# Moving the precomputation of one weight group's block sums from the projections into the feed-forward stage, and one norm's column sums a step earlier

**Profiler page.** One profiled execution on the slowest core, in us unless ns is written; L12 is line 12 of the kernel. 1 busy time (PEld: TensorE's weight loads), 2 busy tenths in 40 slices (PEclk: granted clock), 3 DMA queues, 4 the chain that ended last, 5 costly groups with the idle time before them and its releaser, 6 DMA issues.

```text
span 1399.9 us, 25826 instructions
## 1 busy us (share of the span) xinstructions
PE 1364.9 (97%) x10477; PEld 1330.2 (95%) x10477; DVE 1032.1 (74%) x1407; ACT 743.8 (53%) x1063; POOL 307.1 (22%) x252
## 2 busy tenths in 40 slices
PE   7999999999999999999989999999999999999997
PEld 7899999999899999979989999999999999999997
DVE  5729999887533555633788788888998888798884
ACT  7662244439522443422557565663857657584673
POOL 5736495224433212104510100000000000000000
PEclk9999999999999999999999999999999999999998
DMA  9958599473396844496556867769685555566642
GB/s 347 272 178 236 119 184 251 134 167 107 137 296 198 257 142 93 120 367 210 158 191 219 239 192 212 222 208 295 205 320 174 182 181 180 188 189 212 197 157 62
DMA packets 143125, 279.87 MB, mean 200 GB/s; under 512 B 16856, under 2 KB 33560, under 8 KB 141472
## 3 DMA queue, kind: packets, MB, share of 16 engines
q1 hardware_dynamic: 123104, 240.97, 53.3%
q0 software_dynamic: 17088, 33.56, 13.9%
q10 hardware_dynamic: 2816, 3.70, 0.8%
HBM read 260.07 MB, written 85.22 MB: 247 GB/s over the span
## 4 chain that ended last, share of the span: by engine, by line
PE 73%; DVE 11%; ACT 5%; DMA 4%; POOL 3%; issue 3%; SPq 1%; DVEq 0%; ACTq 0%; POOLq 0%
PE ps L2301 34%; PE ps L1730 6%; PE ps L1843 6%; PE m L2301 6%; DVE ps L2515 6%; PE ps L2137 6%; PE ps L2242 3%; PE m L1811 2%; PE ps L2171 1%; PE ps L2090 1%; PE m L2050 1%; POOL w_split L927 1%; PE ps L2359 1%; PE ps L2150 1%; DMA w_more<-in_wt 1%
## 5 line engine op out<-in xcount | busy, mean ns | idle before, releaser
L927 POOL TENSOR_TENSOR w_split<-w_raw,w_split 128x512 fp32r<-128x512 f32 x114 | 162.7, 1490 | 373.9 <-ACT w_split L1047 373.8
L1843 PE MATMUL ps<-a_op,w_split 128*128 128x344 f32 x1440 | 232.8, 322 | 0.0
L1843 PEld LDWEIGHTS ps<-a_op,w_split 128*128 128x128 f32 x1440 | 226.7, 188 | 0.4
L1555 ACT ACTIVATE comb_a<-raw_a 128x1024 fp32r<-128x1024 f32 x148 | 154.1, 1053 | 117.5 <-DMA raw_a<-in_wt 63.1
L2301 PE MATMUL ps<-d_op,comb_a 128*128 128x258 f32 x1512 | 192.2, 284 | 2.7 <-ACT p L1570 2.0
L2301 PE MATMUL ps<-u_op,comb_a 128*128 128x258 f32 x1512 | 189.4, 283 | 4.7 <-DVE u_op L2924 1.4
L2301 PEld LDWEIGHTS ps<-d_op,comb_a 128*128 128x128 f32 x1512 | 186.1, 189 | 4.6 <-issue 3.5
L2301 PEld LDWEIGHTS ps<-u_op,comb_a 128*128 128x128 f32 x1512 | 184.5, 189 | 6.2 <-issue 2.8
L2933 DVE TENSOR_TENSOR comb_a<-raw_a,comb_a 128x1024 fp32r<-128x1024 f32 x148 | 179.7, 1219 | 1.9 <-ACT comb_a L1555 1.9
L2515 DVE SCALAR_TENSOR_TENSOR ps<-conv_in,par,ps 128x1024 f32<-128x1024 f32 x103 | 133.0, 1291 | 3.3
L1730 PE MATMUL ps<-a_op,w_split 128*128 128x344 f32 x576 | 91.6, 321 | 0.0
(11 more groups left out here) (372 smaller groups left out, 2345.8 us busy)
## 6 DMA issues: line engine op xcount, KB each, us to landing
raw_a<-sums SPq DMA_DIRECT2D x167, 256.0 KB, 3.1
raw_a<-in_wt SPq DMA_DIRECT2D x129, 256.0 KB, 3.1
w_raw<-in_wt SPq DMA_DIRECT2D x59, 512.0 KB, 5.0
sums<-in_wt POOLq DMA_DIRECT2D x28, 1024.0 KB, 12.1
sums<-in_wt SPq DMA_DIRECT2D x14, 1024.0 KB, 9.0
sums<-sums SPq DMA_DIRECT2D x14, 1024.0 KB, 7.9
raw_c<-sums SPq DMA_DIRECT2D x43, 256.0 KB, 3.5
raw_b<-sums SPq DMA_DIRECT2D x42, 256.0 KB, 3.0
```

The lines of the kernel that those rows point to most:

```text
L927: gp.tensor_tensor(split(t, slot)[:, 1, part, :], src, split(t, slot)[:, 0, part, :].bitcast(F32), ALU.subtract).then_inc(w_low_done, 1)
L1555: act.activation(pair_of(j)[0][:, 0:n_, 0], pair_of(j)[1][:, 0:n_, 1], ACT.Copy).then_inc(comb_high, 1)
L1843: last = pe.matmul(PS[0][:, b, 0:CB], w_split[:, p % 2, wp, k, :], a_op[:, k, xp, b * CB:(b + 1) * CB], start=(k == 0 and j == 0), stop=(k ...
```

**Starting point.**

| what | value |
|---|---|
| time, median of 3 runs | 1403.49 us (1401.67 to 1407.13) |
| time of the profiled execution | 1401.67 us |
| span of the profiled execution | 1399.9 us |
| TensorE busy | 1364.9 us, 97% |
| VectorE busy | 1032.1 us, 74% |
| ScalarE busy | 743.8 us, 53% |
| GpSimd busy | 307.1 us, 22% |
| share of the feed-forward matmuls' line in the chain that ended last | 34% (ps) and 6% (m) |
| moved by DMA | 279.87 MB, mean 200 GB/s; SyncE's and ScalarE's queue 53.3% of 16 engines' span, GpSimd's 13.9% |

**Reference program.**

```python
def run_layer(x, l, conv_prefix, s0, mk, mv):
    m, conv_state, s_new = token_mix(rms_norm(x, norm_mix_g[l]), ...)   # conv + gated linear attention
    x = x + m
    x = x + cross_attn(rms_norm(x, norm_xa_g[l]), mk, mv, w_xq[l], w_xo[l])
    h = rms_norm(x, norm_ffn_g[l])
    x = x + jnp.square(jax.nn.relu(h @ w_up[l])) @ w_down[l]            # 1024 -> 4096 -> 1024
    return x, conv_state, s_new
# then a last rms_norm(x, final_g)
```

**Patch.** Five groups of block sums instead of six are made during the projections, six weight tiles apart instead of five; the slots of the old group 6 now serve group 5; group 6 joins group 7 in the feed-forward steps, and the later phases of group 7 move: its first accumulations from steps 5 to 8 to steps 9 to 12, the S2 copies from 10-13 to 14-15, their accumulations from 14-18 to 17-19. The copies of both groups fall on steps 1 to 4. The `half_sums` of the second column half move from step 1 (banks of set 0, after its second product) to step 0 (banks 0 and 1 of set 1, between its fifth and sixth product). `keep_sums` follows them, and so does the last `square_half`, which now precedes the split of weight pair 3 on VectorE.

```diff
 SUMS = ("S1", "S2", "S3", "S4")
-SUM_TIMES = [[T_IN - 3 + 5 * g + d for d in (0, 1, 2, 3, 7, 8, 12, 13)] for g in range(6)]
+SUM_TIMES = [[T_IN - 3 + 6 * g + d for d in (0, 1, 2, 3, 7, 8, 12, 13)] for g in range(5)]
 SUM_TIMES.append([T_XQ + 5, T_XQ + 6, T_XQ + 7, T_XQ + 8, T_XO + 4, T_XO + 6, T_XO + 9, T_XO + 11])
-LATE_SUMS = {7: ((1, 2, 3, 4), (5, 6, 7, 8), (10, 11, 12, 13), (14, 15, 17, 18), (20, 20, 21, 21), (22, 23, 24, 25))}
+LATE_SUMS = {6: ((1, 2, 3, 4), (5, 6, 7, 8), (10, 10, 11, 12), (13, 13, 14, 14), (16, 17, 17, 17), (19, 19, 20, 20)),
+             7: ((1, 2, 3, 4), (9, 10, 11, 12), (14, 15, 15, 15), (17, 18, 18, 19), (21, 21, 21, 21), (22, 23, 24, 25))}
@@ keep_sums (ScalarE)
-                act.activation(halves2(rstd[:, half_cols(1)]), two_banks(0), ACT.Copy).then_inc(sums_read, 2)
+                act.activation(halves2(rstd[:, half_cols(1)]), two_banks(1), ACT.Copy).then_inc(sums_read, 2)
@@ ScalarE's steps
                     relu_first(s)
-                    if s == 1:
+                    if s == 0:
                         keep_sums()
@@ bank_free (TensorE)
-                if s == 2 and i in (0, 2):
+                if s == 1 and i in (0, 2):
                     pe.wait_ge(sums_read, 11)
@@ TensorE's steps
                         product(s, i)
-                        if s == 1 and i == 1:
-                            wait_c11_read(pe, 0)
-                            pe.wait_ge(c_step, 4)
-                            pe.wait_ge(squares_summed, 19 + XO_HALVES)
-                            half_sums((SETS[0][0], SETS[0][2]), lambda b: acc[:, HT + Q * b:HT + Q * (b + 1)])
...
                 product(s, 4)
+                if s == 0:
+                    pe.wait_ge(ps_free, T_SPLIT)
+                    pe.wait_ge(squares_summed, 19 + XO_HALVES)
+                    half_sums((PS[1][:, 0, :], PS[1][:, 1, :]), lambda b: acc[:, HT + Q * b:HT + Q * (b + 1)])
                 product(s, 5)
@@ VectorE, ahead of the steps and in step 0
             residual_half(11)
+            square_half(11)
             low_pair(3)
...
-                if s == 0:
-                    square_half(11)
```

**Estimate beforehand.** The prediction took TensorE to bound the kernel before and after the change. Its terms, -0.5 (projections), +2 (feed-forward hole) and +0.3 (column sums), gave about +1.8 us on 1403.5: 1405.0 us, range 1399 to 1412.

**Effect.** Slower: a run takes 0.81% more time than it did.

The changed kernel took 1415.45 us (median of 6 runs, 1413.62 to 1416.25) against 1403.16 us for the kernel before (1401.67 to 1407.13): ratio 1.0081, 95% interval 1.0065 to 1.0096, so slower.

The account below looks back on a forecast made before the run.

Parts of the forecast that it names:

- TensorE bounds the kernel in the projections, so taking transfers away can free nothing: Projections: TensorE busy 100.00 of 100 us with DMA engines 0.87 busy, so fewer transfers free almost nothing, 0 to 1 us.
- 0 to 1 us gained in the projections: Projections: taking one group's transfers away gains 0 to 1 us, entered in the sum as -0.5 us.
- one more hole, 2 us: Feed-forward steps: one group's added copies and accumulations, eight transfers of 1 MB, cost one more TensorE hole, 2 us.
- The moved column sums, +0.3 us: Feed-forward step 0: sums fill a TensorE wait, -0.7 us; VectorE frees a bank later, +1 us; together about +0.3 us.
- The strongest way to the other side: Feed-forward weight loads queue behind added transfers, 2.3 us per 2 MB: about 9 us, 1413 us; slower by over 0.5%: 0.13.

**Why the prediction was wrong.**

The prediction was 1405.0 us, no change within 0.5%; measured was 0.81% slower. The main cause is the DMA transfers that the change moved, in two places. The copies and accumulations of one weight group, 8 MB moved into the feed-forward steps, cost about 0.57%, 8 us: with that group back in the projections and everything else of the feed-forward stage as changed, the kernel took 1399.77 us, ratio 0.9989 (0.9976 to 1.0001). With the group late as in the changed kernel, and only the second cause below taken away, it took 1408.67 us, ratio 1.0046 (1.0025 to 1.0067). The second cause is one 1 MB copy that the new spacing put ahead of the first key load of the cross-attention. It costs 0.28%, 4 us: moved there alone, in the kernel before, it gave 1406.37 us, ratio 1.0028 (1.0014 to 1.0042). Together they give 0.28 + 0.57 - 0.11 = 0.74% (the last term is the kernel with that group back in the projections), beside 0.81% measured. Two terms of the forecast's sum failed: the gain put down for the projections, and the 2 us put down for the feed-forward steps.

**TensorE bounds the kernel in the projections, so taking transfers away can free nothing: right.** From 100 to 200 us it was busy for 100.00 us in both kernels, while the DMA traffic fell from 184 to 156 GB/s.

**The term "0 to 1 us gained in the projections" was wrong in sign.** It counted how much traffic was taken away, and not where the rest came to stand. With the sums made six tiles apart instead of five, one group's last 1 MB copy falls on the tile in which SyncE loads the first keys of the cross-attention, and is issued ahead of that load, which landed 2.3 us later. TensorE waited 2.87 us instead of 0.61, and the next 24 matmuls took 4.43 us instead of 3.07: the granted clock, 1.00 before the wait, was 0.78 from 485 to 487 us and 0.50, the lower of its levels, from 487 to 489. A table of times is a list of positions in a queue; each has to be laid beside what else that queue issues in the same tile.

**The term "one more hole, 2 us" for the feed-forward steps was too small by a factor of three to four.** The moved group's transfers cost 8 us; against the kernel before it is 0.46%, 6.4 us, if the 0.11% by which the kernel with that group back in the projections was faster is counted as real (its interval includes 1). The arithmetic of the load was about right: 0.12 more DMA share was forecast, and from 720 to 1000 us it rose from 0.75 to 0.86. What was wrong was the step from load to time. The forecast leaned on a stretch of 50 us at a share of 0.87 in which TensorE lost 0.02 us, and took that as proof that load alone is harmless. In the changed kernel the same window, 930 to 980 us, at a share of 0.90, lost 1.95 us. Weight loads that landed in 3.2 to 3.3 us (median) now needed 4.0 to 4.2 us, and this came out at two kinds of place. Where ScalarE also has a norm with two table loads to do, in its step 5, a late load pushes the norm back, and with it the copy that frees a PSUM bank: a wait of TensorE that measured 1.97 us before was 2.77 us after. It was 2.5 to 3.8 us in the five traces with both groups late and accumulations in steps 5 to 8, and 1.3, 2.0, 2.2 and 4.1 us in four with one group late, so its size varies from one execution to the next. It was gone in the two kernels that had no accumulation in steps 5 to 8. From step 8 to step 24 the loss is spread: eight waits of 0.33 to 0.79 us, 4.54 us together, against two of 1.13 us together before. The forecast priced one hole and no small waits.

**A price was left out of both terms: the halved clock.** The wait of 1.97 us in the kernel before left the granted clock at 1.00, and the 24 matmuls behind it needed 3.35 us in two pieces. Behind the wait of 2.77 us in the changed kernel the granted clock was 0.67, 0.50, 0.50 and 0.62 in the four microseconds from 793 us on, and the same 24 matmuls needed 4.74 us. So the wait grew by 0.8 us and cost 2.2 us, most of the 2.66 us lost between steps 4 and 8.

**The moved column sums, +0.3 us: right in being small.** With these moved alone the kernel took 1400.03 us, ratio 0.9995 (0.998 to 1.0009). The trace of the changed kernel shows both halves of the estimate: the sums stand where TensorE would have waited, and the split of weights on VectorE starts later because the add ahead of it waits for ScalarE's square. The net is -0.4 us by the start of step 4.

**The strongest way to the other side named the right cause.** It had weight loads queue behind the added transfers, 2.3 us for every 2 MB, 9 us, and 1413 us. Measured were 8 us for these transfers, and 4 us more that it did not contain. That its size came so near is in part luck: it counted a hole of 2.3 us for every 2 MB, and the trace shows one long wait with a fallen clock behind it, and many small waits.

Reading the trace and the Trainium skill together: the page "DMA: Bandwidth & Descriptors", section "Issuing engines are not separate DMA queues", says that transfers started by ScalarE, SyncE or GpSimd run on the same 16 DMA engines and interleave. This case agrees: in the kernel with the 1 MB copy put back behind the key load, leaving out 4 MB of accumulations on GpSimd's queue brought the landing of SyncE's loads of block sums from a median of 4.1 us back to 3.5, and took the wait of 2.54 us away.

**What to carry to other kernels.**

Before moving background transfers, write down for each new slot what else the same queue issues there and which engine waits for that; one 1 MB transfer ahead of a load that the critical engine was about to need cost 4 us, half as much as 8 MB of traffic elsewhere. Price added DMA load not by the mean share but at the places where the consumer of the loads has its longest other task, and look for holes that already exist there. A wait of TensorE that is near 2 us should be given more than its length if it grows, as the clock may fall behind it: 0.8 us more of waiting cost 2.2 us here.

**What the runs showed of the hardware.**

A VectorE copy of 128x16 took 0.17, 0.83, 0.84, 1.00 or 2.37 us in otherwise alike places, each time with GpSimd additions of 2.4 us running beside it. How long it took depended on when it started. In the kernel before it started within an addition and ended 0.03 us after it:

```profile
215.54 2.40 POOL L898 TENSOR_TENSOR conv_y<-conv_y,tap_terms 128x1024 f32<-128x1024 f32 x1
...
216.97 1.00 DVE L2591 COPY small<-k_t 128x16 f32<-128x16 f32 x1
```

In the kernel that leaves out one group's accumulations the addition had started 0.03 us before the copy, and the copy ended 0.02 us after it:

```profile
217.50 2.38 POOL L903 TENSOR_TENSOR conv_y<-conv_y,tap_terms 128x1024 f32<-128x1024 f32 x1
...
217.53 2.37 DVE L2597 COPY small<-k_t 128x16 f32<-128x16 f32 x1
```

The two copies of 0.17 us started together with an addition or 0.03 us before it. The same work as a reduction took 0.17 us in three of three traces, in one of them 1.5 us into an addition. VectorE in the changed kernel with the reduction:

```profile
217.39 0.17 DVE L2591 TENSOR_REDUCE small<-k_t 128x16 f32<-128x16 f32 x1
```

The Trainium skill, page "SBUF — State Buffer", section "Who interferes with whom", says that a VectorE copy in a two-port mode and a GpSimd instruction exclude each other for the whole instruction, while a reduction never contends; the durations and the ends of the copies here agree. It cost 3.8 us in one trace, but did not show in the medians.

The clock fell behind surprisingly short waits. After TensorE's wait of 2.77 us in the changed kernel the window reads

```profile
794.00:796.00 2.00, 2.00 (x9) 2.00 (x10) 1.82 (x3) 1.60 (x2) 0.00 (x0) 0.50 0.03 9
```

that is 9 matmuls in 2 us where about 17 fit at 1.00; 0.50 is the lower of its two levels, 1.2 GHz. The trace with the moved sums alone shows it after a wait of 2.24 us, and two traces show it near 221 us after one of 2.26. But 1.97 us in the kernel before left it at full speed, and so did 2.41 us in the trace of the changed kernel with that reduction, so the length of the wait alone does not decide.
